# Head sums of squares for the delta rule's l2 norms: four 32-column groups instead of one 16-column one, and a new place in the projection order

## The chip, the cores and the metric

One core of one Trainium2 chip. The metric is the device time of one launch in microseconds, the median of three runs.

## The reference, cut to what matters

The program computes two transformer blocks on 256 tokens, in fp32, the first with 16 extra leading meta tokens (272 tokens in all). The change lies in the first block only. There one input projection yields, among others, the queries and keys of a gated delta rule (8 heads of 128) and the queries, keys and index vectors of a sparse attention:

```python
def _l2norm(x):
    return x * lax.rsqrt(jnp.sum(x * x, axis=-1, keepdims=True) + EPS)
...
    q = _l2norm(q) * (GDN_DK ** -0.5)
    k = _l2norm(k)
...
        s = jnp.einsum('bqhd,bsd->bqhs', qib, ki)
        s = jnp.einsum('bqhs,bqh->bqs', jax.nn.relu(s), wib).astype(jnp.float32)
        s = jnp.where(key_pos[None, None, :] <= posb[None, :, None], s, -jnp.inf)
        _, idx = lax.top_k(s, topk)
```

So for each of 272 tokens the kernel needs 8 sums of squares for keys and 8 for queries, each over the 128 features of a head, and for each of two blocks of 128 queries the index scores over all keys up to the block's end, summed over 8 index heads, and their 64 largest.

## The kernel before, in words

**Layout.** Features lie on partitions, tokens along the free axis. Every large matrix is streamed from HBM in slots of 1 MB; a slot is split into a high and a low part (ScalarE casts `whi`, L506; VectorE, sometimes GpSimd, subtracts to get `wlo`, L513) and TensorE multiplies it in three products (`mm3`, L540). The low part is written over the raw slot, so the DMA of slot s+4 waits until slot s has been multiplied. Slot products go to two pairs of PSUM banks (`lin`); everything small goes through four auxiliary banks (`aux`). Each use of an auxiliary bank has a name and a turn on that bank: TensorE may begin a use only when the reader of the use before it has freed the bank (`fill`, `is_full`, `full`, `is_free`). Which bank a name gets follows from the order of the steps (`use_next`, L396 to L404): the turn goes round banks 0 to 3.

**The stage of the change.** The order of this stage is written out by hand in the list `PROJECT` (L90). TensorE, ScalarE and VectorE each walk through the same list and do their own part of every step, in order, so a step that waits on one engine holds up all later steps of that engine. The steps that matter here:

- `("rot", n)`: a rotary turn; TensorE multiplies (L2391), VectorE combines (L1655, L1658, L1659). `rot 2` is the last one that the index scores need.
- `("av", 0)`, `("ak", 0)`, `("aq", n)`: one streamed slot each, 48 products on TensorE.
- `("idx", t, half)`: four index-score matmuls of query block t (L2400), one head and one auxiliary bank each; the even heads use array rows 0 to 63 and the odd heads rows 64 to 127. ScalarE takes each out with a relu (L1079) and VectorE adds it up (L1672, L1675). After the first half ScalarE also casts a later slot (L506).
- `("l2", 0)`: `pe_head_sums`, the sums of squares. ScalarE has squared keys and queries long before (L1045). Sixteen matmuls, one for a head, all accumulate into one bank: each has as its stationary operand 16 columns of the constant `window`, zero but for one column of ones, so that head n lands in output row n (L2745). ScalarE copies the 16 x 272 result out (L1094).
- `("l2t", 0)`: three transposes turn it so that tokens lie on partitions (L2415), VectorE adds the epsilon and stores (`key_norms`, L1721 to L1723), which frees the bank.
- `("sel", 0)`: gates and norms of the meta tokens are spread over partitions by two small matmuls (L2406, L2408; the second needs `key_norms`), and VectorE finishes them (`decay_meta`, L1710 to L1716).
- `("lo", "aq", 1)`: VectorE's low part of a later slot.
- `("top", 0)`: VectorE takes the 64 largest in eight rounds (L1688, L1689). Between rounds seven and eight it reads the cumulative decays (L1728 to L1731) which TensorE makes in `("cum", 0)` (L2422 to L2425), and with that frees auxiliary bank 0.
- `("avt", 0)`: transposes of the values (L2364).

Before the change, the list begins like this:

```python
PROJECT = [("rot", 0), ("iq", 0), ("iq", 1), ("rot", 1), ("rot", 2), ("av", 0), ("idx", 0, 0), ("lo", "aq", 1), ("l2", 0),
           ("l2t", 0), ("sel", 0), ("idx", 0, 1), ("ak", 0), ("avt", 0), ("top", 0), ("cum", 0), ("idx", 1, 0), ("lo", "aq", 2), ("rot", 3), ("rot", 4),
```

Auxiliary banks by turn: the first four index scores use banks 3, 0, 1, 2, the sums bank 3, their transposes bank 0, `sel` bank 1, the next four scores 2, 3, 0, 1, the value transposes 2 and 3, `cum` bank 0, and the first four scores of block 1 banks 1, 2, 3, 0.

Of the kernel before, what the change touches and what calls it, by code (L numbers as in the profile page):

```python
# [21 lines left out]
ALU = mybir.AluOpType  # L22
# [3 lines left out]
P = 128  # L26
# [3 lines left out]
META = 16  # L30
QLO = META - 4
SEQ = 256
T1 = META + SEQ
# [5 lines left out]
EPS = 1e-6  # L39
# [25 lines left out]
for _name, _count in PARAMS:  # L65
# [2 lines left out]
NPAR = _at  # L68


CONST1 = [("ident", 128), ("window", 32), ("upper", 128), ("upper16", 128), ("ones16", 128), ("spread", 128), ("head", 8),
          ("levels", 4 * 128), ("cosa", T1), ("sina", T1), ("cosi", T1), ("sini", T1), ("turna", 128),
          ("turni", 128), ("past", 2 * T1)]
CONST2 = [("rcos", SEQ), ("rsin", SEQ), ("decay", 4 * SEQ), ("past2", 2 * SEQ)]
CCOL = {}
_at = 0
for _name, _count in CONST1:
    CCOL[_name] = _at
# [3 lines left out]
for _name, _count in CONST2:  # L82
# [4 lines left out]
FIRST_LEVEL = 4  # L87
BLOCK = 1 << FIRST_LEVEL

PROJECT = [("rot", 0), ("iq", 0), ("iq", 1), ("rot", 1), ("rot", 2), ("av", 0), ("idx", 0, 0), ("lo", "aq", 1), ("l2", 0),  # L90
           ("l2t", 0), ("sel", 0), ("idx", 0, 1), ("ak", 0), ("avt", 0), ("top", 0), ("cum", 0), ("idx", 1, 0), ("lo", "aq", 2), ("rot", 3), ("rot", 4),
           ("aq", 0), ("idx", 1, 1), ("lo", "aq", 3), ("aq", 1), ("rot", 5), ("top", 1), ("aq", 2), ("rot", 6), ("aq", 3),
           ("rot", 7)]

# [47 lines left out]
def program(nc, stream, params, const1, const2, x_in, x_tok, gains, y_out):  # L142
    ctx = ExitStack()
    with ctx:
# [37 lines left out]
        rstd = nxt("rstd", [P, T1])  # L182
# [4 lines left out]
        s2 = nxt("s2", [P, 2])  # L187
        gqn = nxt("gqn", [P, 2, 8])
        gss = nxt("gss", [P, 2, 8])
        rhead = rstd[0:16]  # L190
        spare = PCOL["conv"]
        knorm, kroot, kgain, kgrow = (par[:, spare + 17 * n:spare + 17 * n + 17] for n in range(4))
        kmeta = par[0:META, spare + 68:spare + 76]
        PC = -(-cursor[0] // 64) * 64
        c1 = at("c1", PC, [P, NC1])
# [8 lines left out]
        aq = at("aq", B + 43520, [P, 8, SEQ])  # L204
        ak = at("ak", B + 51712, [P, 2, T1])
        av = at("av", B + 53888, [P, 3, NCOL])
        iq = at("iq", B + 56960, [P, 4, SEQ])
# [23 lines left out]
        sqq = at("sqq", HB, [P, 8, T1])  # L231
        sqk = at("sqk", B + 101376, [P, 8, T1])
# [136 lines left out]
        def is_free(ins, name):  # L369
            ins.then_inc(aux_free[USE[name][0]], 1)  # L370
# [12 lines left out]
        ident = cst("ident")  # L383
# [222 lines left out]
        n = 0  # L606
# [169 lines left out]
        def wide(a, w):  # L776
            return a.rearrange("p (n w) -> p n w", w=w)
# [260 lines left out]
        def act_attend(act, own):  # L1038

            b = full(act, "small_t")  # L1040
# [39 lines left out]

            for step in PROJECT:
                if step[0] == "idx":
                    relus(step[1], step[2])
                    if step[2] == 0:
                        load_hi(FIRST[("av", "ak")[step[1]]] + 3, 0)
                elif step[0] == "avt":
                    act.wait_ge(S("pad"), 1)
                    b = full(act, "avt0")
                    is_free(nc.scalar.copy(av[:, 0:2], wide(b[:], NCOL)), "avt0")
                    b = full(act, "avt1")  # L1090
                    is_free(nc.scalar.copy(av[0:META, 2], b[0:META, 0:NCOL]), "avt1")
                elif step[0] == "l2":
                    b = full(act, "l2sum")
                    is_free(nc.scalar.copy(rhead[0:16, 0:T1], b[0:16, 0:T1]), "l2sum")  # L1094
                elif step[0] in STEP_SLOTS:
                    if step[0] == "ak":
                        act.wait_ge(S("bcg"), 1)
                        own.link(nc.scalar.activation(kroot, knorm, ACT.Sqrt))
                    project_out(step[0], step[1])
                    if step == ("iq", 0):  # L1100
                        squares(0, sqq, META)
                    if step == ("iq", 1):
                        decay()
# [31 lines left out]
            for t in range(2):  # L1135
                for hh in range(H1 + 1):
                    if hh < H1 and hh % 2 == 0:
                        b = full(act, f"tr{t}_{hh}")
# [10 lines left out]
                    if hh % 4 == 0 and hh:  # L1149
                        g = hh // 4 - 1  # L1150
                        b = full(act, f"pv{t}_{g}")
# [469 lines left out]
        def dve_body(dve, own):  # L1621
# [96 lines left out]
            def key_norms():  # L1718

                b = full(dve, "l2t")  # L1720
                nc.vector.tensor_scalar(kmeta, b[0:META, 40:48], EPS, None, ALU.add)  # L1721
                nc.vector.tensor_scalar(gqn[:], wide(b[:, 0:32], 16)[:, :, 0:8], EPS, P * P * EPS, ALU.add, ALU.mult)
                is_free(nc.vector.tensor_scalar(knorm[:, 0:16].rearrange("p (c n) -> p c n", n=8),  # L1723
                                                wide(b[:, 0:32], 16)[:, :, 8:16], EPS, None, ALU.add), "l2t")

            def decay_sums():
                b = full(dve, "cum")
# [29 lines left out]
            for t in range(2):  # L1757
                W = META + P + t * P
                lm = lms[t]
                for hh in range(H1):  # L1760
                    b = full(dve, f"log{t}_{hh}")
# [17 lines left out]
            for t in range(2):  # L1779
                for hh in range(1, H1, 2):  # L1780
                    b = full(dve, f"tr{t}_{hh}")
# [16 lines left out]
            for j in range(4):  # L1798
                s, u = FIRST["wbg"] + j, pair_first["wbg"] + j
                a = slice(2 * j, 2 * j + 2)  # L1800
# [525 lines left out]
        def pe_body(pe):  # L2326
# [7 lines left out]
            b = fill("small_t")  # L2334
            for c, (t0, m) in enumerate(CHUNKS):
                ins = nc.tensor.transpose(b[0:m, 32 * c:32 * c + 24], smf[0:24, t0:t0 + m], ident[0:24, 0:24])
# [73 lines left out]
            def head_rows():  # L2410

                after(pe, "l2sum")
                b = fill("l2t")
                for c, (t0, m) in enumerate(CHUNKS):
                    ins = nc.tensor.transpose(b[0:m, 16 * c:16 * c + 16], rhead[0:16, t0:t0 + m], ident[0:16, 0:16])  # L2415
                is_full(ins, "l2t")

            def decay_sums():
# [14 lines left out]

            for step in PROJECT:
                if step[0] == "rot":
# [30 lines left out]
            for t in range(2):  # L2466
                for hh in range(H1 + 1):
                    if hh % 4 == 0 and hh < H1:
                        pe.wait_ge(S("prob"), 2 * t + hh // 4 + 1)
                    if hh < H1:  # L2470
                        b = fill(f"tr{t}_{hh}")
                        for c, (t0, m) in enumerate(CHUNKS):
                            if c == 1 and t == 0:
                                continue
                            ins = nc.tensor.transpose(b[0:m, c * P:c * P + P], lms[t][:, hh, t0:t0 + m], ident)
                        is_full(ins, f"tr{t}_{hh}")
                        gate_part(3 + t, hh, hh + 1)
                    if hh:
                        g = hh - 1
                        after(pe, f"tr{t}_{g}")  # L2480
                        name = f"pv{t}_{g // 4}"
                        b = fill(name) if g % 4 == 0 else AUX[USE[name][0]]
                        cs = [c for c in range(3) if t or c != 1]
                        for c in cs:
                            ins = nc.tensor.matmul(b[:, (g % 4) * P:(g % 4) * P + P],  # L2485
                                                   av[:, c, (g // 4) * P:(g // 4) * P + P], pT[:, g % 2, c],
                                                   start=c == 0, stop=c == 2)
# [249 lines left out]
        def pe_head_sums(pe):  # L2737


            b = fill("l2sum")  # L2740
            pe.wait_ge(S("l2sq"), 2)
            for n in (*range(8, 16), *range(8)):
                src, t0 = (sqk, 0) if n >= 8 else (sqq, META)
                a = CCOL["window"] + 15 - n
                ins = nc.tensor.matmul(b[0:16, t0:T1], c1[:, a:a + 16], src[:, n % 8, t0:T1], start=n == 8, stop=n == 7)  # L2745
            is_full(ins, "l2sum")

        def pe_token_slot(name, s0, it, j, hi, lo):
# [252 lines left out]
def constants():  # L3001
    f = np.float32
    i = np.arange(P)
    same16 = (i[:, None] // 16) == (i[None, :] // 16)
    up = i[:, None] <= i[None, :]
    c = {"ident": np.eye(P), "window": np.tile(np.arange(32) == 15, (P, 1)), "upper": up, "upper16": up & same16, "ones16": same16,
         "spread": (i[:, None] == i[None, :] % 16), "head": i[:, None] // 16 == np.arange(8)[None, :]}
    lev = []
    lev.append(-((i[:, None] < i[None, :]) & same16).astype(f))
    for n in range(FIRST_LEVEL, NLEVEL):  # L3010
        b = 1 << n
        col = i[None, :] // b
        lev.append(-((col % 2 == 1) & (i[:, None] // b == col - 1)).astype(f))
    c["levels"] = np.concatenate(lev, 1)
    pos = np.arange(T1, dtype=f)
    for tag, dim in (("a", 128), ("i", 64)):
        inv = (f(10000.0) ** (-np.arange(0, dim, 2, dtype=f) / f(dim))).astype(f)
        ang = pos[None, :] * inv[i % (dim // 2)][:, None]
        c["cos" + tag], c["sin" + tag] = np.cos(ang), np.sin(ang)
        turn = np.zeros((P, P), f)  # L3020
        for m in range(P):
            lo = m % dim < dim // 2
            turn[m + dim // 2 if lo else m - dim // 2, m] = -1.0 if lo else 1.0
        c["turn" + tag] = turn
    past = [np.where(pos[None, :] <= (META + t * P + i)[:, None], 0.0, -BIG) for t in range(2)]
    c["past"] = np.concatenate(past, 1)
    p2 = np.arange(SEQ, dtype=f)
    inv = (f(1.0) / (f(10000.0) ** np.linspace(0.0, 1.0, P, dtype=f))).astype(f)
    ang = inv[:, None] * p2[None, :]
    c["rcos"], c["rsin"] = np.cos(ang), np.sin(ang)  # L3030
    log_gamma = np.log1p(-np.power(2.0, -5.0 - np.arange(4)))
    rel = p2[None, :] - i[:, None]
    c["decay"] = np.concatenate([np.where(rel >= 0, np.exp(lg * np.maximum(rel, 0)) / 16.0, 0.0) for lg in log_gamma], 1)
    c["past2"] = np.concatenate([np.where(p2[None, :] <= (t * P + i)[:, None], 0.0, -BIG) for t in range(2)], 1)
    return (np.concatenate([np.asarray(c[n], f) for n, _ in CONST1], 1),
            np.concatenate([np.asarray(c[n], f) for n, _ in CONST2], 1))
# [64 lines left out]
```

## Time and profile before

| | |
|---|---|
| median of 3 runs | 1267.7 us (1267.64 to 1267.85) |
| span of the profiled execution | 1268.2 us |
| TensorE busy | 1254.3 us (99%) |
| VectorE busy | 919.6 us (73%) |
| ScalarE busy | 699.2 us (55%) |
| GpSimd busy | 154.3 us (12%) |
| chain that ended last | TensorE 86%, VectorE 8%, ScalarE 4% |

The profile is that of one execution; its span is 0.5 us above the median of the timed runs. The stage of the change lies between about 95 and 165 us of the span. TensorE's matmul records overlap one another, since matmuls are pipelined: a record lasts 0.28 to 0.4 us while one starts every 0.12 to 0.23 us. One fp32 matmul of the program is two matmul instructions in the trace.

### The profile page before, as it was taken

How to read it: one execution, taken by the hardware profiler on the slowest of the kernel's cores; microseconds unless marked ns; L12 is line 12 of the kernel's file. 1: busy time of each engine (PE TensorE's matmuls, PEld its weight loads, DVE VectorE, ACT ScalarE, POOL GpSimd, SP SyncE). 2: the span in 40 equal slices, each digit the busy share in tenths (PEclk: the TensorE clock that was granted, in tenths of full speed). 3: DMA queues.
4: the chain of work that ended last, by engine and by line, in shares of the span. 5: the costliest groups of instructions: out<-in, count | busy, mean ns of one | idle time of the engine just before them, and what ended most of it. 6: DMA issues, size and time to landing. Idle time of an engine off the chain costs nothing.

```text
span 1268.2 us, 23324 instructions
## 1 busy us (share of the span) xinstructions
PE 1254.3 (99%) x9041; PEld 1169.6 (92%) x9041; DVE 919.6 (73%) x1290; ACT 699.2 (55%) x1082; POOL 154.3 (12%) x113
## 2 busy tenths in 40 slices
PE   9999999999999999999999999999999999999998
PEld 8997999999989998889998989999889998999986
DVE  6886874878778774447734547999758777999954
ACT  5556465654456343345354546666547567766642
POOL 0000142000000000000000001642200000464310
PEclk9999999999999999999999999999999999999999
DMA  7552332322355555555553444555564444454562
GB/s 300 189 173 101 133 134 101 133 68 68 152 197 188 195 179 185 198 170 182 183 209 109 156 173 167 198 169 195 194 221 171 162 154 163 167 188 175 197 224 93
DMA packets 30315, 212.83 MB, mean 168 GB/s; under 512 B 3488, under 2 KB 3616, under 8 KB 5152
## 3 DMA queue, kind: packets, MB, share of 16 engines
q1 hardware_dynamic: 29088, 206.53, 46.9%
q0 software_dynamic: 1152, 5.24, 1.1%
q8 instruction: 55, 0.90, 0.3%
q14 instruction: 20, 0.16, 0.0%
HBM read 210.71 MB, written 1.05 MB: 167 GB/s over the span
## 4 chain that ended last, share of the span: by engine, by line
PE 86%; DVE 8%; ACT 4%; DMA 1%; issue 1%; SPq 0%; DVEq 0%; ACTq 0%
PE lin L540 50%; PE lin L702 21%; DVE wlo L513 3%; PE lin L2883 2%; PE lin L567 2%; ACT whi L506 2%; PE lin L569 1%; DMA raw<-in_stream 1%; PE aux L2627 1%; PE aux L2599 1%; PE aux L2485 1%; ACT lm L1377 1%; PE aux L725 1%; PE aux L2745 1%; PE aux L2555 1%
## 5 line engine op out<-in xcount | busy, mean ns | idle before, releaser
L513 DVE TENSOR_TENSOR wlo<-raw,whi 128x2048 fp32r<-128x2048 f32 x183 | 427.4, 2338 | 170.8 <-ACT whi L506 170.1
L506 ACT CAST whi<-raw 128x2048 fp32r<-128x2048 f32 x192 | 365.3, 1906 | 179.5 <-DMA raw<-in_stream 147.0
L540 PE MATMUL lin<-xhi,whi 128*128 128x256 f32 (+2 forms) x1616 | 461.5, 286 | 1.0 <-DVE wlo L513 1.0
L540 PE MATMUL lin<-xlo,whi 128*128 128x256 f32 (+2 forms) x1616 | 457.0, 283 | 0.0
L540 PE MATMUL lin<-xhi,wlo 128*128 128x256 f32 (+2 forms) x1616 | 454.7, 281 | 0.0
L540 PEld LDWEIGHTS lin<-xhi,whi 128*128 128x128 f32 x1616 | 304.1, 188 | 3.0 <-DVE wlo L513 1.2
L540 PEld LDWEIGHTS lin<-xhi,wlo 128*128 128x128 f32 x1616 | 306.1, 189 | 0.0
L540 PEld LDWEIGHTS lin<-xlo,whi 128*128 128x128 f32 x1616 | 304.6, 189 | 0.4
L865 POOL TENSOR_TENSOR fu<-fs,ft 128x256 f32<-128x256 f32 x44 | 86.2, 1958 | 259.4 <-ACT fs L1479 259.4
L2292 DVE SCALAR_TENSOR_TENSOR ft<-fy,par,ft 128x254 f32<-128x254 f32 (+1 forms) x176 | 109.5, 661 | 5.9 <-DVE ft L2292 0.2
L540 PE MATMUL lin<-whi,xhi 128*128 128x256 f32 x256 | 74.2, 290 | 0.0
L540 PE MATMUL lin<-wlo,xhi 128*128 128x256 f32 x256 | 71.9, 281 | 0.0
L540 PE MATMUL lin<-whi,xlo 128*128 128x256 f32 x256 | 71.8, 280 | 0.0
L702 PE MATMUL lin<-whi,flo 128*128 128x512 f32 x176 | 70.2, 399 | 0.0
L702 PE MATMUL lin<-wlo,fhi 128*128 128x512 f32 x176 | 69.4, 394 | 0.0
L702 PE MATMUL lin<-whi,fhi 128*128 128x512 f32 x176 | 69.1, 393 | 0.0
L1479 ACT ACTIVATE fs<-ft 128x256 f32<-128x256 f32 x44 | 18.4, 419 | 70.1 <-DVE ft L2292 70.1
L1471 ACT ACTIVATE ft<-fy,par 128x256 f32<-128x256 f32 x88 | 48.2, 595 | 15.4 <-DVE fy L2284 15.4
L837 POOL DMA_DIRECT2D gp<-in_gains x6 | 3.3, 549 | 409.0 <-DVE top L2124 241.8
L702 PE MATMUL lin<-whi,ulo 128*128 128x512 f32 x128 | 51.1, 399 | 0.0
L702 PE MATMUL lin<-wlo,uhi 128*128 128x512 f32 x128 | 50.4, 394 | 0.0
L702 PE MATMUL lin<-whi,uhi 128*128 128x512 f32 x128 | 50.3, 393 | 0.0
(454 smaller groups left out, 2123.2 us busy)
## 6 DMA issues: line engine op xcount, KB each, us to landing
raw<-in_stream SPq DMA_DIRECT2D x193, 1024.0 KB, 4.9
gp<-in_gains POOLq DMA_DIRECT2D x6, 512.0 KB, 3.9
c<-in_const SPq DMA_DIRECT2D x1, 1460.0 KB, 16.0
h<-in_x SPq DMA_DIRECT2D x2, 544.0 KB, 4.4
c<-in_const POOLq DMA_DIRECT2D x1, 1024.0 KB, 6.5
ht<-in_xtok POOLq DMA_DIRECT2D x1, 1024.0 KB, 9.6
out<-ht SPq DMA_DIRECT2D x1, 512.0 KB, 2.6
out<-ht SPq DMA_DIRECT2D x2, 256.0 KB, 2.0
```

Of the source, the lines that this page charges most:

```text
L506: nc.scalar.copy(whi[:, s0 % 4], raw[:, s0 % 4]).then_inc(hi_ready, 1)
L513: nc.vector.tensor_tensor(wlo[:, s0 % 4], raw[:, s0 % 4], whi[:, s0 % 4].bitcast(F32), ALU.subtract).then_inc(lo_ready, 1)
L540: ins = nc.tensor.matmul(out, a, b, start=start and n == 0, stop=stop and n == 2)
L567: nc.tensor.matmul(out, hi[:, kt, a], w[:, s0 % 4, kt], start=kt == 0 and n == 0, stop=False)
L569: ins = nc.tensor.matmul(out, lo[:, kt, a], whi[:, s0 % 4, kt], start=False, stop=kt == KT - 1)
L702: ins = nc.tensor.matmul(PS[u % 2][:, c], a, b[:, kt - first], start=g == 0 and kt == first and n == 0, stop=g == group - 1 and kt == end ...
L725: ins = nc.tensor.transpose(AUX[bank][:, at + c * P:at + c * P + P], ht[:, c, kt * P:kt * P + P], ident)
L865: nc.gpsimd.tensor_tensor(fu[:, s0 % 2], fs[:, s0 % 2], ft[:, s0 % 2, 1], ALU.mult)\
L1471: ins = nc.scalar.activation(ft[:, p, t], fy[:, p, t], ACT.Identity, scale=pdyn(f"f_conv{k}", (t * FT2 + j) * 3 + 2 + 12 * it), bias=pdyn( ...
L1479: nc.scalar.activation(fs[:, p], ft[:, p, 0], ACT.Silu).then_inc(S("f_silu"), 1)
L2292: ins = nc.vector.scalar_tensor_tensor(ft[:, p, t, sh:SEQ], fy[:, p, t, 0:SEQ - sh], pdyn(f"f_conv{k}", col), ft[:, p, t, sh:SEQ], ALU.mul ...
L2883: ins = nc.tensor.matmul(PS[u % 2][:, c], a, b[:, kt - 4 * g], start=kt == 0 and n == 0, stop=kt == KT - 1 and n == 2)
```

## The change: what it does

The sixteen matmuls of `pe_head_sums` no longer write to one strip of 16 output rows. They are issued in four rounds of four; matmul g of a round writes output rows 32g to 32g+31, and so uses array columns 32g to 32g+31. Its stationary operand is 32 columns of `window` (which grows from 32 to 40 columns), with the ones in column r. Head 4(r % 2)+g of the keys (r = 2, 3) or queries (r = 0, 1) lands in row 32g+r. The result now spans 128 partitions: ScalarE copies 128 x 272, the transposes have 128 rows in and out and a 128-column moving operand, and `key_norms` reads its columns with a stride of 32.

In `PROJECT`, `l2` moves ahead of the first index scores, directly behind `av`; `l2t` comes between the two halves of index scores; `("lo", "aq", 1)` and `sel` come behind the second half. By turn, the sums use bank 3, the first four scores banks 0, 1, 2, 3, the transposes bank 0, the next four scores 1, 2, 3, 0, `sel` bank 1; from the value transposes on the banks are as before. All tiles behind the constants in SBUF move by 32 bytes.

```diff
-CONST1 = [("ident", 128), ("window", 32), ("upper", 128), ...
+CONST1 = [("ident", 128), ("window", 40), ("upper", 128), ...
...
-PROJECT = [("rot", 0), ("iq", 0), ("iq", 1), ("rot", 1), ("rot", 2), ("av", 0), ("idx", 0, 0), ("lo", "aq", 1), ("l2", 0),
-           ("l2t", 0), ("sel", 0), ("idx", 0, 1), ("ak", 0), ("avt", 0), ("top", 0), ("cum", 0), ("idx", 1, 0), ("lo", "aq", 2), ("rot", 3), ("rot", 4),
+PROJECT = [("rot", 0), ("iq", 0), ("iq", 1), ("rot", 1), ("rot", 2), ("av", 0), ("l2", 0), ("idx", 0, 0), ("l2t", 0),
+           ("idx", 0, 1), ("lo", "aq", 1), ("sel", 0), ("ak", 0), ("avt", 0), ("top", 0), ("cum", 0), ("idx", 1, 0), ("lo", "aq", 2), ("rot", 3), ("rot", 4),
...
-        rhead = rstd[0:16]
+        rhead = rstd
...
-                    is_free(nc.scalar.copy(rhead[0:16, 0:T1], b[0:16, 0:T1]), "l2sum")
+                    is_free(nc.scalar.copy(rhead[:], b[:, 0:T1]), "l2sum")
...
-                nc.vector.tensor_scalar(kmeta, b[0:META, 40:48], EPS, None, ALU.add)
-                nc.vector.tensor_scalar(gqn[:], wide(b[:, 0:32], 16)[:, :, 0:8], EPS, P * P * EPS, ALU.add, ALU.mult)
-                is_free(nc.vector.tensor_scalar(knorm[:, 0:16].rearrange("p (c n) -> p c n", n=8),
-                                                wide(b[:, 0:32], 16)[:, :, 8:16], EPS, None, ALU.add), "l2t")
+                rows = b[:, 0:3 * P].rearrange("p (c g r) -> p c r g", c=3, r=32)
+                nc.vector.tensor_scalar(kmeta.rearrange("p (a g) -> p a g", g=4), rows[0:META, 2, 2:4], EPS, None, ALU.add)
+                nc.vector.tensor_scalar(gqn[:].rearrange("p c (a g) -> p c a g", g=4), rows[:, 0:2, 0:2], EPS, P * P * EPS,
+                                        ALU.add, ALU.mult)
+                is_free(nc.vector.tensor_scalar(knorm[:, 0:16].rearrange("p (c a g) -> p c a g", c=2, g=4),
+                                                rows[:, 0:2, 2:4], EPS, None, ALU.add), "l2t")
...
-                    ins = nc.tensor.transpose(b[0:m, 16 * c:16 * c + 16], rhead[0:16, t0:t0 + m], ident[0:16, 0:16])
+                    ins = nc.tensor.transpose(b[0:m, c * P:c * P + P], rhead[:, t0:t0 + m], ident)
...
-            for n in (*range(8, 16), *range(8)):
-                src, t0 = (sqk, 0) if n >= 8 else (sqq, META)
-                a = CCOL["window"] + 15 - n
-                ins = nc.tensor.matmul(b[0:16, t0:T1], c1[:, a:a + 16], src[:, n % 8, t0:T1], start=n == 8, stop=n == 7)
+            for r in (2, 3, 0, 1):
+                src, t0 = (sqk, 0) if r >= 2 else (sqq, META)
+                a = CCOL["window"] + 3 - r
+                for g in range(4):
+                    ins = nc.tensor.matmul(b[32 * g:32 * g + 32, t0:T1], c1[:, a:a + 32], src[:, 4 * (r % 2) + g, t0:T1],
+                                           start=r == 2, stop=r == 1)
```

## Rows read from the trace of the kernel before

**Rows 1.** The page: busy time of each engine and share of the span.

```profile
PE 1254.3 (99%) x9041; PEld 1169.6 (92%) x9041; DVE 919.6 (73%) x1290; ACT 699.2 (55%) x1082; POOL 154.3 (12%) x113
```

**Rows 2.** Stretches: length; PE, PEld, DVE, ACT, POOL busy; clock, DMA share, GB/s.

```profile
103.50:109.50 6.00, 6.00 (x49) 5.97 (x48) 4.91 (x5) 5.89 (x9) 0.00 (x0) 1.00 0.44 167
109.80:111.00 1.20, 0.05 (x1) 0.00 (x0) 1.17 (x2) 0.61 (x1) 0.00 (x0) 1.00 0.06 7
...
112.00:115.70 3.70, 3.70 (x17) 1.58 (x18) 2.78 (x5) 2.23 (x4) 0.00 (x0) 1.00 0.56 237
...
119.10:122.50 3.40, 2.75 (x23) 2.33 (x23) 1.74 (x10) 1.55 (x6) 0.00 (x0) 1.00 0.00 0
122.50:125.90 3.40, 3.40 (x17) 3.40 (x16) 2.95 (x13) 1.16 (x2) 0.00 (x0) 0.50 0.01 2
125.90:129.30 3.40, 3.40 (x29) 3.40 (x28) 2.64 (x12) 0.00 (x0) 0.00 (x0) 1.00 0.00 0
...
272.60:276.00 3.40, 2.19 (x19) 2.03 (x18) 3.40 (x14) 1.88 (x4) 0.00 (x0) 1.00 0.00 0
```

**Rows 3.** Timeline of PE, 109 to 121 us: start, length, line, operation, shapes, idle before.

```profile
111.07 0.76 PE L2400 MATMUL aux<-ik,iq 64*128 64x144 f32 x8 [1.22 <-DVE iq L1659]
111.96 3.84 PE L2745 MATMUL aux<-sqk,c 128*16 128x272 f32 x16
115.64 3.62 PE L2745 MATMUL aux<-sqq,c 128*16 128x256 f32 x16
119.72 0.32 PE L2415 MATMUL aux<-c,rstd 16*128 16x16 f32 x3 [0.47 <-ACT rstd L1094]
...
120.45 0.38 PE L2408 MATMUL aux<-par,c 16*128 16x8 f32 x2 [0.18 <-DVE par L1723]
```

**Rows 4.** Instructions of L2745: count, duration in ns (min/median/max), first and last start.

```profile
L2745 PE MATMUL aux<-sqk,c x16: 392/392/402, 112.0 to 115.4; 128*16 128x272 f32 x16
```

**Rows 5.** Timeline, index scores of query block 1, second half.

```profile
138.93 1.19 PE L2400 MATMUL aux<-ik,iq 64*128 64x272 f32 x8
```

**Rows 6.** Timeline of ACT, 111 to 120 us.

```profile
111.62 0.84 ACT L1079 ACTIVATE irelu<-aux 128x144 f32<-128x144 f32 x4 [1.12 <-PE aux L2400]
112.31 1.92 ACT L506 CAST whi<-raw 128x2048 fp32r<-128x2048 f32 x1
119.29 0.38 ACT L1094 COPY rstd<-aux 16x272 f32<-16x272 f32 x1 [5.06 <-PE aux L2745]
```

**Rows 7.** Timeline of DVE, 112 to 125 us.

```profile
112.42 1.31 DVE L1675 SCALAR_TENSOR_TENSOR iscore<-irelu,wix,iscore 128x144 f32<-128x144 f32 x3
114.34 2.29 DVE L513 TENSOR_TENSOR wlo<-raw,whi 128x2048 fp32r<-128x2048 f32 x1 [0.60 <-ACT whi L506]
120.08 0.15 DVE L1721 TENSOR_SCALAR par<-aux 16x8 f32<-16x8 f32 x1 [3.45 <-PE aux L2415]
...
120.87 0.18 DVE L1710 TENSOR_TENSOR gtmp<-aux,c 128x24 f32<-128x24 f32 x1 [0.48 <-PE aux L2408]
...
121.75 1.78 DVE L1675 SCALAR_TENSOR_TENSOR iscore<-irelu,wix,iscore 128x144 f32<-128x144 f32 x4
123.57 0.31 DVE L1688 MAX8 top<-iscore 128x8 f32<-128x144 f32 x1
...
124.32 0.31 DVE L1688 MAX8 top<-iscore 128x8 f32<-128x144 f32 x1
```

**Rows 8.** Timeline of all engines, 129 to 132.5 us, behind the key slot.

```profile
129.21 0.82 PE L2364 MATMUL aux<-c,avf 128*128 128x128 f32 x6
...
130.75 1.47 PE L2400 MATMUL aux<-ik,iq 64*128 64x272 f32 x8
130.92 0.18 DVE L1728 COPY gcum<-aux 128x17 f32<-128x17 f32 x1 [2.14 <-PE aux L2425]
...
131.29 0.15 DVE L1731 TENSOR_TENSOR ktsc<-aux,gcum 128x1 f32<-128x1 f32 x1
```

**Rows 9.** Waits of PE from 146 us to the end, longest first.

```profile
PE aux L2599 <- ACT eg L1193: 1.2, 1, 1.2
```

More of the change, by code:

```diff
@@ L68 @@
 NPAR = _at
-CONST1 = [("ident", 128), ("window", 32), ("upper", 128), ("upper16", 128), ("ones16", 128), ("spread", 128), ("head", 8),
+CONST1 = [("ident", 128), ("window", 40), ("upper", 128), ("upper16", 128), ("ones16", 128), ("spread", 128), ("head", 8),
           ("levels", 4 * 128), ("cosa", T1), ("sina", T1), ("cosi", T1), ("sini", T1), ("turna", 128),
@@ L3005, in constants @@
     up = i[:, None] <= i[None, :]
-    c = {"ident": np.eye(P), "window": np.tile(np.arange(32) == 15, (P, 1)), "upper": up, "upper16": up & same16, "ones16": same16,
+    c = {"ident": np.eye(P), "window": np.tile(np.arange(40) == 3, (P, 1)), "upper": up, "upper16": up & same16, "ones16": same16,
          "spread": (i[:, None] == i[None, :] % 16), "head": i[:, None] // 16 == np.arange(8)[None, :]}
```

## The prediction

> **What bounds the kernel now.** I read the page first: TensorE is busy 99% of the span [rows 1], so a microsecond counts only if TensorE does less, runs faster or waits less. Then the stretches around the changed steps, for busy time and clock: in the value slot TensorE starts a product every 0.125 us (49 in 6.00); then it stands still for 1.2 us [rows 2]. The timeline of TensorE says why: the first index scores wait for the last rotation on VectorE; behind them come the sums of squares, 3.84 and 3.62 us, 7.3 us from the first start (111.96) to the last end (119.26) [rows 3]. In that time ScalarE is idle (5.06 us before its copy) [rows 6] and so is VectorE (3.45 us before the key norms) [rows 7]. [...] Half a clock for 3.4 us costs 1.7 us.
>
> **The change, part by part.**
>
> *Sums in four column groups.* The first eight matmuls are 16 instructions, one every (3.84 − 0.39)/15 = 0.23 us, the queries' one every (3.62 − 0.38)/15 = 0.216 us [rows 3, 4]: each instruction streams its columns alone. Does the array take several at once if they use different parts of it? No row shows column groups, but one shows row groups: eight index-score instructions of 272 columns, alternating between the upper and lower rows, take 1.19 us [rows 5]. One after another they would take 7 x 0.23 + 0.39 = 2.0 us, two by two 3 x 0.23 + 0.39 = 1.1 us. They ran two by two, and both passes of a matmul did. I take the same for four column groups: four rounds of two passes, 4 x 0.23 + 3 x 0.216 + 0.38 = 1.95 us instead of 7.3. The bounds: 7.3 us if they run in turn (the L2745 rows as they are), 3.8 us if only two at a time do, as in rows 5. Nothing suggests less than 1.95, since each group must stream its own 8 instructions. I take 1.95, as the row groups reached their full factor.
>
> [...]
>
> *The place.* TensorE leaves the value slot at about 109.75, and the sums need only squares made long before, so they fill the 1.2 us wait for VectorE (index scores possible from about 111.05). They end at about 111.7.
>
> *What follows, with the banks.* ScalarE copies the sums (0.38 [rows 6]; more partitions, same columns): 112.1. Scores 1 to 3 go meanwhile; the fourth needs the sums' bank and comes at 112.15 to 112.6. The relus run from 112.15, four in 0.84 [rows 6], to 113.0; ScalarE then casts (1.92) until 114.95. Before, VectorE's first score began 0.32 us behind the first relu (111.62), so now at 112.5, and four take 3 x 0.47 + 0.37 = 1.8 [rows 7]: 114.3. The transposes lie on TensorE at 112.5 to 113.0: six of the very same shapes take 0.82 [rows 8], three 0.55, against 0.32 before [rows 3], and VectorE's lag covers that. The key norms come behind the scores, 0.3 us: 114.6. Here is the added wait: the eighth index score now needs bank 0, which the key norms free; behind it on TensorE stand `sel` and the key slot. It ends at 115.1. `sel` needs the relu of score five, behind the cast: 115.3. Its four short instructions (two took 0.38 [rows 3]) let the key slot start at 115.75; before, it started at about 121.6. TensorE is 5.8 us ahead, and the 1.7 us of the slow clock may be gone as well.
>
> *But VectorE is not.* From 115.3 it has the second scores 1.78, the low part 2.29 (moved behind them), `decay_meta` 0.88 (120.87 to 121.75) [rows 7]: 120.3, where the top rounds began at 123.57. Seven rounds at 0.75 (123.57 to 124.32): 125.6. Then it reads the decays, 0.52 (130.92 to 131.44) [rows 8], which frees bank 0 at 126.15. Before, that was at 131.44, and VectorE had waited 2.14 us for TensorE just ahead of it [rows 8]. TensorE now has the key slot until 115.75 + 6.0 = 121.75, value transposes and cumulative decays 1.54 (129.21 to 130.75): 123.3, three scores, and then waits at the fourth for bank 0 until 126.15: a new wait of about 2.4 us. So the chain is set by VectorE: 131.44 − 126.15 = 5.3 us, which I round to 5.2 for the switches between array groupings. Whether the clock falls in the key slot doesn't matter: the 2.4 us of slack cover 1.7.
>
> *Behind.* From bank 0 on the list is as before, and both engines carry the same lead, so the order of waits stays: both go on 5.2 us earlier. Weight slots are asked for when earlier ones are finished, so they move too, and the longest later wait of TensorE is 1.2 us on ScalarE's work, no fixed time [rows 9]. The 4 KB more of constants and the strided reads of 8 to 16 columns I put at nothing (VectorE's three reads take 0.15 us each [rows 7]; doubled, they would add 0.3 to the chain). The 32-byte shift of most tiles has no row; I put it at nothing, and 0.3 us either way in the range.
>
> *Sum.* Against the profiled span: 1268.2 − 5.2 = 1263.0. That span is 0.5 us above the median of the timed runs, so the forecast is 1267.7 − 5.2 = **1262.5 us**.
>
> **The rivals.**
>
> 1. *Only two column groups at a time, or loads that hold them up.* The sums take 3.8 us, 1.8 more, all of it on the chain through relus and VectorE: gain 3.4, 1264.3 us. For it: nowhere does the trace show four at a time. Against it: the full factor of rows 5, and weight loads of 16 columns that are over long before the next start.
>
> 2. *The clock falls in the new wait.* [...] Against: 1.2 us of standing still at 109.8 with short work around it left the clock at 1.00, and so did a stretch of 3.4 us at 272.6 with only 2.19 busy [rows 2]. For: this wait is twice as long as any in these rows. The one fall that the trace has came behind narrow and short matmuls, not behind a long wait.
>
> 3. *No side-by-side work at all.* The sums end at about 117.0, every step up to bank 0 moves by 5.35 us, bank 0 is free at 131.5: 1267.8 us, no change. What the filled wait at 109.8 gives is then spent on the later low part and the wait for bank 0. For it: no row shows column groups, so none excludes it.
>
> 4. *Slower.* Four column groups that do not pipeline: each instruction waits until the one before has left the array. Place: the sums. Price: 16 x 0.39 + 16 x 0.38 = 12.3 us instead of 7.1 between starts, and with the relus and VectorE's chain behind them bank 0 comes at 136.8, 1273.0 us. It decides as soon as the sums take more than 7.2 us; below that the change cannot lose. Against: instructions on one part of the array do pipeline [rows 3, 4], and those on two do as well [rows 5].
>
> **How the numbers follow.** Forecast 60%, rival 1 12%, rival 2 12%, rival 3 9%, rival 4 7%. The forecast's own spread is ±0.7 (strided reads, shift, switches). The range of 1261.4 to 1265.2 takes in the forecast and rivals 1 and 2. What a measurement can tell from no change is 0.2%, 2.5 us: the forecast and nearly all of rivals 1 and 2 lie beyond it. Faster 0.81; same 0.11 (rival 3, and rivals 1 and 2 together); slower 0.08.
>
> **What would show it.** Sums: 32 records of L2745 in about 2 us, starts in fours; in two or three times that, rival 1; in 7 or more, rivals 3 and 4. Place: no idle time of TensorE at 109.8. Bank 0: a wait of TensorE of over 2 us within the first index scores of block 1, released by VectorE's L1731, and no wait of VectorE at L1728. Clock: 1.00 in the slot behind that wait, else rival 2. Rotation of the first attention keys (L2391, at 132.15 before) at about 127; if it comes at 127 and the end still isn't 5 us earlier, the step "both carry the same lead" is wrong.

## The result and the profile after

The changed kernel takes 1255.86 us (median of 4 runs, 1255.62 to 1258.89) against 1267.67: 0.9909 of the time before, 95% interval 0.9896 to 0.9921, so 11.8 us less where 5.2 were forecast. The span of its profiled execution is 1253.8 us, that of before was 1268.2. That difference, 14.4 us, is larger than the one of the medians; most of the reason is found below (the clock in the profiled execution of before).

The page of the changed kernel: TensorE is still busy 99%, but with 14 us less.

```profile
PE 1240.3 (99%) x9041; PEld 1164.2 (93%) x9041; DVE 918.2 (73%) x1290; ACT 699.1 (56%) x1082; POOL 174.6 (14%) x113
```

The timeline of TensorE behind the value slot, which answers to [rows 3]: start, length, line, operation, shapes, idle before.

```profile
109.97 1.12 PE L2748 MATMUL aux<-sqk,c 128*32 128x272 f32 x16
110.91 1.05 PE L2748 MATMUL aux<-sqq,c 128*32 128x256 f32 x16
111.88 1.08 PE L2402 MATMUL aux<-ik,iq 64*128 64x144 f32 x8
112.90 0.55 PE L2417 MATMUL aux<-c,rstd 128*128 128x128 f32 x3
113.38 0.75 PE L2402 MATMUL aux<-ik,iq 64*128 64x144 f32 x6
114.83 0.51 PE L2402 MATMUL aux<-ik,iq 64*128 64x144 f32 x2 [0.70 <-DVE par L1725]
115.42 0.41 PE L2408 MATMUL aux<-bg,c 16*128 16x16 f32 x2
```

The sixteen key instructions occupy 0.94 us up to the first query instruction, where before they took 16 x 0.23 = 3.7: four run at a time. Both parts end at 111.96, 2.0 us after the first start (forecast 1.95, before 7.3). The 1.2 us of standing still at 109.8 are gone. The added wait is there: the last index score of the second half waits 0.70 us for the key norms (L1725).

VectorE over the same stretch, which answers to [rows 7] and [rows 8]:

```profile
112.75 0.37 DVE L1672 SCALAR_TENSOR_TENSOR iscore<-irelu,wix,c 128x144 f32<-128x144 f32 x1 [0.86 <-ACT irelu L1079]
114.47 0.15 DVE L1722 TENSOR_SCALAR par<-aux 16x8 f32<-16x8 f32 x1
115.31 1.78 DVE L1675 SCALAR_TENSOR_TENSOR iscore<-irelu,wix,iscore 128x144 f32<-128x144 f32 x4 [0.53 <-ACT irelu L1079]
117.01 2.28 DVE L513 TENSOR_TENSOR wlo<-raw,whi 128x2048 fp32r<-128x2048 f32 x1
119.21 0.18 DVE L1710 TENSOR_TENSOR gtmp<-aux,c 128x24 f32<-128x24 f32 x1
120.08 0.30 DVE L1688 MAX8 top<-iscore 128x8 f32<-128x144 f32 x1
125.32 0.18 DVE L1730 COPY gcum<-aux 128x17 f32<-128x17 f32 x1
125.69 0.15 DVE L1733 TENSOR_TENSOR ktsc<-aux,gcum 128x1 f32<-128x1 f32 x1
```

Each of these steps came within about 0.3 us of the forecast, which stands in brackets: first score 112.75 (112.5), top rounds 120.08 (120.3), bank 0 free at 125.84, the end of the last row (126.15), and no wait at the decays, where there had been 2.14 us [rows 8]. TensorE, on the other side, came later than forecast: its first scores of block 1, the ones that end with bank 0, start at 125.12, where the forecast had 123.3.

```profile
125.12 1.49 PE L2402 MATMUL aux<-ik,iq 64*128 64x272 f32 x8
```

The clock, in the columns of [rows 2]:

```profile
112.20:115.60 3.40, 2.62 (x21) 1.82 (x17) 1.99 (x8) 3.38 (x10) 0.00 (x0) 1.00 0.61 253
115.60:119.00 3.40, 3.40 (x16) 3.38 (x16) 3.09 (x5) 1.50 (x3) 0.00 (x0) 0.50 0.00 0
...
119.00:122.40 3.40, 3.40 (x29) 3.40 (x28) 3.09 (x16) 0.22 (x1) 0.00 (x0) 1.00 0.01 2
```

The granted clock falls to 0.50 here too (from 115.6 to 119.0; before, from 122.5 to 125.9 [rows 2]), again behind a stretch of short matmuls and waits and again under the key slot. The sums ahead of it took 2.0 us and not 7.3, so the fall doesn't need the long narrow sums. Nor do these bring it each time: of the twelve traces of this document, all five with four-group sums have a clock of 0.50 in the key slot, and of the seven with 16-column sums only two (the kernel before and the new order alone). Why is open.

At the first rotation of the attention keys the lead is 5.6 us (126.62 in the chain that ended last, against 132.22), at the first query rotation 5.7. There the forecast ended; the lead did not. Matched matmul by matmul it is 6.3 us at 300 us of the span, 8.3 at 550, 11.2 at 915 and 14.3 at the end. TensorE's waits in these 1100 us are nearly the same ones, none over 1.2 us, and their sum is about 1 us longer than before, so they don't explain a gain. TensorE simply starts its matmuls more often. The same 60 us of L702, products with 512 moving columns, first in the kernel before, then in the changed one (length, PE busy and count, PEld busy and count, clock, DMA share, GB/s):

```profile
482.00:542.00 60.00, 60.00 (x259) 48.28 (x258) 1.00 0.54 184
```

```profile
482.00:542.00 60.00, 60.00 (x264) 49.24 (x263) 1.00 0.56 193
```

1.9% more matmuls at the same clock. From start to start the records in this window give 233.3 ns before and 228.9 ns after.

### The profile page after: what moved, and what is told of

Read it like the earlier page. It is cut to its first block, busy times and chain, and to the rows that moved or that the text cites. A ratio compares the mean times of both kernels' runs of the same rounds, so it can differ in the third digit from the quotient of the medians.

```text
span 1253.8 us, 23324 instructions
## 1 busy us (share of the span) xinstructions
PE 1240.3 (99%) x9041; PEld 1164.2 (93%) x9041; DVE 918.2 (73%) x1290; ACT 699.1 (56%) x1082; POOL 174.6 (14%) x113
## 4 chain that ended last, share of the span: by engine, by line
PE 88%; DVE 7%; ACT 3%; issue 1%; DMA 0%; DVEq 0%; POOL 0%; SPq 0%; ACTq 0%; POOLq 0%
PE lin L540 51%; PE lin L702 22%; DVE wlo L513 3%; PE lin L567 2%; PE lin L2887 2%; ACT whi L506 1%; PE lin L569 1%; PE aux L2629 1%; PE aux L2601 1%; PE aux L725 1%; PE aux L2487 1%; ACT lm L1377 1%; PE aux L2557 1%; ACT lm2a L1377 0%; PE aux L2433 0%
## 5 line engine op out<-in xcount | busy, mean ns | idle before, releaser
L513 DVE TENSOR_TENSOR wlo<-raw,whi 128x2048 fp32r<-128x2048 f32 x183 | 422.4, 2311 | 167.0 <-ACT whi L506 166.5
L540 PE MATMUL lin<-xhi,whi 128*128 128x256 f32 (+2 forms) x1616 | 460.2, 285 | 1.0 <-DVE wlo L513 1.0
L540 PE MATMUL lin<-xlo,whi 128*128 128x256 f32 (+2 forms) x1616 | 455.8, 282 | 0.0
L540 PE MATMUL lin<-xhi,wlo 128*128 128x256 f32 (+2 forms) x1616 | 455.7, 282 | 0.0
L540 PEld LDWEIGHTS lin<-xhi,whi 128*128 128x128 f32 x1616 | 305.6, 189 | 2.9 <-DVE wlo L513 1.3
L540 PEld LDWEIGHTS lin<-xhi,wlo 128*128 128x128 f32 x1616 | 305.8, 189 | 0.0
L540 PEld LDWEIGHTS lin<-xlo,whi 128*128 128x128 f32 x1616 | 304.3, 188 | 0.4
L865 POOL TENSOR_TENSOR fu<-fs,ft 128x256 f32<-128x256 f32 x44 | 107.3, 2439 | 259.2 <-ACT fs L1479 259.2
L2294 DVE SCALAR_TENSOR_TENSOR ft<-fy,par,ft 128x254 f32<-128x254 f32 (+1 forms) x176 | 114.8, 691 | 5.9 <-DVE ft L2294 0.2
L540 PE MATMUL lin<-whi,xhi 128*128 128x256 f32 x256 | 73.9, 288 | 0.0
L540 PE MATMUL lin<-wlo,xhi 128*128 128x256 f32 x256 | 71.9, 281 | 0.0
L540 PE MATMUL lin<-whi,xlo 128*128 128x256 f32 x256 | 71.8, 281 | 0.0
L702 PE MATMUL lin<-whi,fhi 128*128 128x512 f32 x176 | 69.4, 394 | 0.0
L702 PE MATMUL lin<-whi,flo 128*128 128x512 f32 x176 | 69.0, 392 | 0.0
L702 PE MATMUL lin<-wlo,fhi 128*128 128x512 f32 x176 | 68.3, 388 | 0.0
L831 POOL TENSOR_TENSOR wlo<-raw,whi 128x2048 fp32r<-128x2048 f32 x6 | 27.5, 4579 | 166.3 <-DVE aq L1659 152.8
L702 PE MATMUL lin<-whi,uhi 128*128 128x512 f32 x128 | 50.5, 395 | 0.0
L702 PE MATMUL lin<-whi,ulo 128*128 128x512 f32 x128 | 50.2, 392 | 0.0
```

The source lines that it names most:

```text
L513: nc.vector.tensor_tensor(wlo[:, s0 % 4], raw[:, s0 % 4], whi[:, s0 % 4].bitcast(F32), ALU.subtract).then_inc(lo_ready, 1)
L540: ins = nc.tensor.matmul(out, a, b, start=start and n == 0, stop=stop and n == 2)
L702: ins = nc.tensor.matmul(PS[u % 2][:, c], a, b[:, kt - first], start=g == 0 and kt == first and n == 0, stop=g == group - 1 and kt == end ...
L831: nc.gpsimd.tensor_tensor(wlo[:, s % 4], raw[:, s % 4], whi[:, s % 4].bitcast(F32), ALU.subtract)\
L865: nc.gpsimd.tensor_tensor(fu[:, s0 % 2], fs[:, s0 % 2], ft[:, s0 % 2, 1], ALU.mult)\
L2294: ins = nc.vector.scalar_tensor_tensor(ft[:, p, t, sh:SEQ], fy[:, p, t, 0:SEQ - sh], pdyn(f"f_conv{k}", col), ft[:, p, t, sh:SEQ], ALU.mul ...
```

## The experiments

What was open: whether the steady gain belongs to the placement of the tiles in SBUF (the constants grew by 32 bytes a partition, and everything behind them moved), to the changed stage, or to the execution. Four kernels took the change apart; the kernel before took 1268.17 us beside them (18 runs, 1267.45 to 1270.17).

**The shift alone.**

```diff
 (kernel before)
-        HB = PC + 4 * NC1
+        HB = PC + 4 * NC1 + 32
```

> The kernel before, with nothing but the start of all tiles behind the constants (h, xhi, xlo, qkv, uhi, fhi and the rest) moved by 32 bytes, to a multiple of 64, as in the changed kernel. Theory A (the placement of the tiles speeds up TensorE from start to start all along the run): 1261 to 1263 us, 0.4 to 0.5% faster; the 512-column matmuls of L702 start every 0.229 us instead of 0.2335, and the lead over the kernel before grows steadily from about 300 us to the end. Rival B (the faster pitch in the trace of the changed kernel belongs to that execution, or follows from the changed stage): 1267.7 us, 0.2335 us.

Measured: 1260.09 us (1260.01 to 1260.39), ratio 0.9936 (0.9919 to 0.9952). 8.1 us for one line, without any of the change's steps. L702 in the window used above:

```profile
482.00:542.00 60.00, 60.00 (x264) 49.23 (x263) 1.00 0.57 193
```

Rival B has fallen. The time is 0.9 us below theory A's range; in this trace the clock never fell under the key slot.

**The change without the shift.**

```diff
 (changed kernel)
-        HB = PC + 4 * NC1
+        HB = PC + 4 * NC1 + 32
```

> The changed kernel, its tiles back at their old offset within 64 bytes (32 bytes of padding behind the constants). Theory A: the stage alone is left, 1261.9 to 1262.6 us, a lead of 5.2 to 5.8 us that is complete at about 146 us and stays level to the end. Rival B: 1255.9 us as the changed kernel.

Measured: 1263.62 us (1263.04 to 1263.81), ratio 0.9961 (0.9947 to 0.9975): 4.5 us less than before, and 7.8 more with the shift on top (to 1255.86). That is 1 us above theory A's range. L702 is back at the old rate. Matched with the trace of before, the lead no longer grows all along the run: 5.7 us from 128 to 545 us, then 6.5 from 700 to the end. The step of 0.8 belongs to the comparison and not to the stage. The padding puts the tiles 64 bytes further than in the kernel before, and the kernel before with that move alone (below) makes the same step against that trace; matched with it, the lead is level, 4.0 to 4.1 us from 128 us to the end.

```profile
482.00:542.00 60.00, 60.00 (x259) 48.19 (x258) 1.00 0.54 183
```

**The new order alone** (the kernel before with the new `PROJECT`, 16-column sums).

> The kernel before with the new order of PROJECT alone; sums on 16 columns, old offsets. By the chain through VectorE, sums of 7.3 us instead of 1.95 put bank 0 free at about 131.5 us, as before: 1267.5 to 1268.0 us. Rival (the filled wait of 1.2 us is worth itself wherever the chain goes): 1266.5 us.

Measured: 1269.12 us (1268.37 to 1270.03), ratio 1.0008 (0.9998 to 1.0018). No gain, as the chain through VectorE has it, and if anything 1 us lost (1.1 us above the forecast's upper end). TensorE waits 1.0 us for the key norms at the last index score, a wait that the old order didn't have there; that this wait is the lost microsecond is not shown.

```profile
PE aux L2400 <- DVE par L1723: 1.0, 1, 1.0
```

The rival, 1.2 us for the filled gap, is refuted.

**The groups alone** (the changed kernel with the old `PROJECT`, old offsets).

> The four column groups in the old order of PROJECT, old offsets. The sums end 5.3 us earlier, and nothing waits for more than they did: VectorE starts the top rounds at about 120.3 and TensorE reaches the cumulative decays at 125.6, or at 127.3 if the clock still falls in the key slot. Forecast 1262.5 us with the clock at 1.00, 1264.2 us with a fall. Rival (the new order is needed for the gain): 1265 us or more.

Measured: 1265.38 us (1263.94 to 1265.66), ratio 0.9976 (0.9965 to 0.9987). The clock fell (0.50 from 117.4 to 120.7 us), so the forecast was 1264.2; 1.2 too low, and the rival's figure, 1265 us or more, is the one that was measured. TensorE's timeline of this kernel shows what the order is good for once the sums are short:

```profile
110.65 0.76 PE L2402 MATMUL aux<-ik,iq 64*128 64x144 f32 x8 [1.22 <-DVE iq L1659]
...
116.49 0.38 PE L2410 MATMUL aux<-par,c 16*128 16x8 f32 x2 [1.47 <-DVE par L1725]
```

The old 1.2 us wait is back, and `sel` waits 1.47 us for key norms that stand behind a 2.3 us low part on VectorE. With the short sums the start of TensorE's key slot counts, and so the order counts: 1.8 us between this kernel and the change without the shift (1265.38 to 1263.62).

**Which tiles.** Four variants of the kernel before, with 1268.02 us for it beside them (19 runs). In the first the tiles behind `xhi` and `xlo` move by 32 bytes, those two and the ones at `h`'s place stay. In the second `xhi` and `xlo` move by 32, the tiles behind them by 64. In the last two everything behind the constants moves by 96 and by 64.

```diff
-        B = HB + 8704
-        xhi = at("xhi", B, [P, KT, T1], F32R)
-        xlo = at("xlo", B + 8704, [P, KT, T1], F32R)
+        B = HB + 8704 + 32                                  # second: + 64
+        xhi = at("xhi", B - 32, [P, KT, T1], F32R)
+        xlo = at("xlo", B - 32 + 8704, [P, KT, T1], F32R)
...
-        HB = PC + 4 * NC1
+        HB = PC + 4 * NC1 + 96                              # fourth: + 64
```

Theory S in what follows: what costs is a 128-column stationary operand that starts 32 bytes past a multiple of 64. Its figure for the first of these variants was 1261.5 us: the matmuls of L702, whose stationary operands lie behind `xhi` and `xlo`, start every 0.229 us and those of L540 as before, an estimate from 1500 matmuls at 4.4 ns each (233.3 less 228.9), 6.6 us. The traces have 1200 records of L702, which makes 5.3 us.

> The kernel before, with the tiles behind h moved by 32 bytes to a multiple of 64 (uhi, fhi, rhi, dhi and their low parts, qkv, work tiles), but xhi, xlo, h and the constants at their old offsets. [...] Rival M (the moving operand or the other engines' traffic is what counts): L702, whose moving operand whi did not move in any kernel, stays at 0.2335 us, and the gain is in L540 or spread: 1264 to 1268 us.

Measured: 1262.31 us (1262.13 to 1262.48), ratio 0.9955 (0.9938 to 0.9971), 0.8 above theory S's figure. L702, whose stationary operands moved and whose moving operand did not, has the fast rate:

```profile
482.00:542.00 60.00, 60.00 (x264) 49.23 (x263) 1.00 0.56 193
```

> Only xhi and xlo start at a multiple of 64; all tiles behind them lie 64 bytes further than before, so 32 past a multiple of 64 as before. Theory S: L702 at 0.2335 us, L540 with xhi and xlo moving 0.5 ns faster (118.3 instead of 118.9), 1265.5 to 1267 us. Rival M: most of the gain of the full shift, 1262 us or less.

Measured: 1265.47 us (1264.91 to 1267.66), ratio 0.9982 (0.9972 to 0.9991). L702 is slow:

```profile
482.00:542.00 60.00, 60.00 (x259) 48.20 (x258) 1.00 0.56 193
```

So 5.7 us come with the tiles behind `xhi` and `xlo`, among them the stationary operands of L702, and 2.6 us with `xhi` and `xlo`, the moving operands of most L540 matmuls; together 8.3, about the 8.1 of the whole shift. Theory S names the larger part, not all. Work tiles of the other engines moved along with the stationary operands; no run moves the one kind without the other, so that L702's gain lies with its stationary operands is argued, not shown.

> The kernel before, all tiles behind the constants moved by 96 bytes, which puts them at a multiple of 128 and 512 from the start of the arena. If 64 bytes are the unit: 1260.1 us, as with 32 bytes. If a coarser unit counts (128 or 512): faster still, 1258 us or less, with L702 below 0.229 us.

Measured: 1258.57 us (1258.45 to 1259.19), ratio 0.9925 (0.9909 to 0.9942), between the two forecasts and nearer to the coarser unit's. L702 starts more often than in any kernel so far:

```profile
482.00:542.00 60.00, 60.00 (x266) 49.70 (x265) 1.00 0.56 193
```

> The kernel before, all tiles behind the constants moved by 64 bytes: 32 past a multiple of 64, as before. If only the place within 64 bytes counts: 1268 us and L702 at 0.2335 us. [...]

Measured: 1267.40 us (1266.98 to 1269.2), ratio 0.9996 (0.9986 to 1.0006), L702 as before:

```profile
482.00:542.00 60.00, 60.00 (x259) 48.20 (x258) 1.00 0.54 188
```

Moving by 64 bytes gives at most little (0.6 us, and the interval takes in nothing at all), while 32 bytes give 8.1: the place within 64 bytes counts. Something coarser adds about 1.5 us, by times whose intervals overlap and by L702's rate, 226.7 ns from start to start. Which coarser unit that is was not tried. Why a tile 32 bytes off costs time is not shown.

This last kernel also isolates the clock, since it is the kernel before in all else and its profiled execution kept a granted clock of 1.00 behind the sums:

```profile
119.00:122.40 3.40, 2.75 (x23) 2.33 (x23) 1.73 (x10) 1.54 (x6) 0.00 (x0) 1.00 0.00 0
122.40:125.80 3.40, 3.40 (x29) 3.40 (x28) 2.95 (x13) 1.17 (x2) 0.00 (x0) 1.00 0.01 2
```

The chains that ended last (start, length, what) of this kernel, of the kernel before, and of the change without the shift:

```profile
121.52 6.21 PE lin L540 x48
...
130.58 1.11 PE aux L2391 x4
```

```profile
121.62 7.76 PE lin L540 x48
...
132.22 1.11 PE aux L2391 x4
```

```profile
115.89 7.73 PE lin L540 x48
...
126.53 1.11 PE aux L2393 x4
```

The key slot takes 6.21 us at a clock of 1.00, 7.76 and 7.73 with the fall to 0.50. Without the fall the old stage reaches the rotation at 130.58, in the profiled execution of before at 132.22. Spans lie 1.8 us below the times of the same executions (1263.45 and 1261.7; 1260.08 and 1258.3), so the profiled execution of before took about 1270.0 us. Of the 18 runs of that kernel beside the first variants, 4 took 1269.3 us or more.

**Both together, further, and a test of the chain.** With 1267.87 us for the kernel before beside them (7 runs):

```diff
 (changed kernel, both)
-        HB = PC + 4 * NC1
+        HB = PC + 4 * NC1 + 64
 (the second one also)
-           ("idx", 0, 1), ("lo", "aq", 1), ("sel", 0), ("ak", 0), ("avt", 0), ("top", 0), ("cum", 0),
+           ("idx", 0, 1), ("sel", 0), ("ak", 0), ("avt", 0), ("top", 0), ("lo", "aq", 1), ("cum", 0),
```

> The changed kernel with another 64 bytes of padding, so that its tiles start where those of the 96-byte shift did. If the stage and the placement are separate causes they add up: 1255.9 us less what the 96-byte shift had over the 32-byte one (1260.1 - 1258.6), 1254.4 us; L702 at about 0.227 us. If a part of the changed kernel's lead came from both together: outside 1253.9 to 1255.0 us.

Measured: 1254.85 us (1253.99 to 1255.69), ratio 0.9897 (0.988 to 0.9913). It lies within the expected 1253.9 to 1255.0, as it would if the causes add. Its interval overlaps that of the changed kernel (0.9896 to 0.9921), so the extra microsecond is likely, not certain.

> As the one before, and the low part of slot aq1 (2.29 us of VectorE) moved from ahead of the top rounds to behind them. The prediction's chain: VectorE, through the top rounds, frees bank 0 and sets the start of the rest. Then bank 0 comes 2.3 us earlier and TensorE is ahead by what it still waits there: 0.3 us if the clock fell in the key slot, up to 2 us if it did not: 1252.4 to 1254.1 us. Rival (TensorE with its slow clock is what ends last): 1254.4 us, no change; and if the low part is late for its slot, slower.

Measured: 1258.11 us (1254.76 to 1258.44), ratio 0.9915 (0.9898 to 0.9931): by the medians 3.3 us slower than the one beside it, though one run of the four was as fast as that one (1254.76). My forecast missed. VectorE, in its timeline:

```profile
125.24 0.18 DVE L1730 COPY gcum<-aux 128x17 f32<-128x17 f32 x1 [2.19 <-PE aux L2427]
...
127.10 2.29 DVE L513 TENSOR_TENSOR wlo<-raw,whi 128x2048 fp32r<-128x2048 f32 x1
```

VectorE came 2.2 us early to the decays and waited there for TensorE, whose key slot ran on the slow clock: TensorE was last, as the rival had it. The low part then delayed VectorE's part of the key rotations, on which TensorE waits (waits of TensorE, 110 to 170 us: total, times, longest), and behind these waits the clock fell a second time, to 0.50 from 137.4 to 140.7 us (the rows are in the columns of [rows 2]):

```profile
PE aux L2402 <- DVE ctmp L1655: 1.0, 2, 0.7
```

```profile
133.80:137.30 3.50, 2.50 (x14) 1.57 (x13) 3.19 (x9) 3.06 (x6) 0.00 (x0) 1.00 0.81 269
137.40:140.70 3.30, 3.30 (x18) 3.30 (x17) 3.09 (x4) 0.00 (x0) 0.00 (x0) 0.50 0.05 20
```

## Why the prediction was wrong

**The failed step** is in "Behind": "The 32-byte shift of most tiles has no row; I put it at nothing, and 0.3 us either way in the range." The shift alone was worth 8.1 us (1268.17 to 1260.09), all along the run and not in the stage of the change, and that is more than the whole forecast gain of 5.2. It had no row, so its bounds should have been worked out: nearly every one of the run's 9041 matmul instructions reads a tile that moved, so one nanosecond each is 9 us. A term without a row that touches 9000 instructions can't be put within 0.3 us.

**Sums in four groups: right.** 2.0 us instead of 7.3, the full factor of four that the estimate of 1.95 took. Nor did the loads hold the matmuls up, as rival 1 has it: all loads of the sums use the same 128 rows, and in the changed kernel the four loads of the second round start at 109.99 to 110.01 us, while the first four matmuls, which start at 109.97 to 109.99, have records until 110.38 to 110.40; the next four start at 110.22.

**The place, the banks and VectorE's chain: right** to about 0.3 us in the trace, and the order alone gains nothing, as rival 3's sum implies.

**The size of the stage: too large.** Forecast were 5.2 us. The change without the shift is 4.5 us below the kernel before (1268.17 to 1263.62), but its tiles also lie 64 bytes further. Between kernels whose tiles lie alike, each measured against the kernel before beside it, the stage is worth 3.9 us (both 64 bytes further: 4.5 less 0.6), 3.7 (both 32: 11.8 less 8.1) and 3.6 (both 96: 13.0 less 9.4). Each of these terms has an interval of 1 to 2 us either way, but the three agree. So 3.7 and 8.1 make up the 11.8 us of the result.

Between the two profiled executions the rotation comes 5.6 us earlier, near the forecast, because the one of before lost 1.6 us to the clock (132.22 against 130.58). Most timed runs, by their times, did not. Against an execution whose clock stayed at 1.00 the rotation comes 4.05 us earlier (126.53 in the change without the shift). I subtracted a gain read from one of the longer executions from a median of shorter ones. The line "That span is 0.5 us above the median of the timed runs" hid it: spans lie 1.8 us below the times, so that execution was 2.3 us above the median. Alone, this error would have left the forecast about 1.5 us too low; with the shift left out it came to be 6.6 us too high.

**The new wait for bank 0 of 2.4 us: mostly eaten.** The key slot began at 116.17, 0.4 us later than forecast, and the clock fell to 0.50 under it and cost TensorE about 1.3 us more of that slack (the slot takes 7.51 us in the chain of the changed kernel, 6.25 in that of the shift alone, whose clock stayed at 1.00), as the forecast had allowed with 1.7, half of the 3.4 us at 0.50 in [rows 2]. The eight instructions of the first scores of block 1 take 1.49 us, where they take 1.47 before [rows 8] and eight of the same shape take 1.19 in the second half [rows 5]: a wait of over 2 us is not there. So TensorE and VectorE arrive almost together, and moving VectorE's work could not gain. Rival 2 (a clock of 0.50 in the slot behind the wait, 1.7 us back, 1264.2 us) did not come about in the changed kernel. In the last experiment the clock did fall behind waits (0.50 from 137.4 us, behind waits of 0.30 and 0.70 us), and there TensorE had no slack.

Rivals 1, 3 and 4 (groups that do not run side by side) are refuted by the 0.94 us for sixteen instructions.

## What to carry to other kernels

A change in the size of one tile moves all tiles behind it; before the gain is put down to the edit, run the old kernel with the move alone. Here tiles at a multiple of 64 bytes (8.1 us, and 9.4 with the 96-byte shift) were worth more than the edit (3.7 us). The filled wait of 1.2 us gave nothing by itself (1269.12 against 1268.17 us), since another engine's chain set the next meeting point. And before a gain is read from one profiled execution, its clock falls and its time have to be compared with the timed runs.

## What the runs showed of the hardware that I had not expected

- With the tiles behind `xhi` and `xlo`, its 128-column fp32 stationary operands among them, 32 bytes past a multiple of 64, the 512-column matmul of L702 starts every 233.3 ns; with them at a multiple of 64, every 228.9; with the 96-byte shift, every 226.7 (482 to 542 us in the traces named above).
- GpSimd pays for it. Its L865 takes 1958 ns before and 2439 ns in the changed kernel, and what decides is not where its own tiles lie but where `xhi` and `xlo` do. The first line is from the page of the variant in which the tiles behind those two moved, the second from that in which they alone moved to a multiple of 64:

```profile
L865 POOL TENSOR_TENSOR fu<-fs,ft 128x256 f32<-128x256 f32 x44 | 86.3, 1960 | 258.6 <-ACT fs L1479 258.6
```

```profile
L865 POOL TENSOR_TENSOR fu<-fs,ft 128x256 f32<-128x256 f32 x44 | 107.4, 2442 | 260.4 <-ACT fs L1479 260.4
```

  VectorE's L2292 goes the same way, 661 ns in the first and 691 in the second. GpSimd is busy 14% of the span and the lead of TensorE doesn't shrink there, so no cost shows; why the two slow down was not tried.
